# The second section sum of the first norm by matrix products from its rows, and another order of the first loads

## The chip, the core and the metric

One core of a Trainium2 chip runs the whole program. The metric is device time of one execution in microseconds (us), the median of three runs. The engines that matter here are TensorE (PE for its matmuls, PEld for its weight loads), VectorE (DVE), ScalarE (ACT) and the queue of SyncE (SP), which issues most DMA transfers. Each engine works through its own instructions in order and waits on semaphores.

## What is computed

The reference is a transformer block with two kinds of attention and a mixture of experts, followed by a second block with a short convolution and a gated feed-forward. All data are float32, the sequence has 1024 rows of 1024 features. Only its first lines matter here: the shift and scale of the first norm come out of a matrix product of one conditioning row, and the normed x is then projected.

```
mod = jax.nn.silu(c) @ w_ada[l] + b_ada[l]
shift1, scale1, gate1, shift2, scale2, gate2 = jnp.split(mod, 6, axis=-1)
h = rms_norm(x, norm1_g[l]) * (1.0 + scale1[:, None, :]) + shift1[:, None, :]
z = h @ w_in[l]
c_q, c_kv, k_pe, dq, dk, dv = jnp.split(z, offsets, axis=-1)
```

A **section** below is one sixth of that first product: 1024 columns of `w_ada`, 4 MB, weighted by silu(c) and summed over its 1024 rows. Section 0 gives shift1, section 1 gives scale1. Both are needed before the first projection can begin.

## The kernel before

All of this is at the start of the function `diff_attention`, in the first 60 us of the program. Features lie in eight blocks of 128 (KD = 8, P = 128), rows of x in eight tiles of 128 (NT = 8).

**The loads.** SP issues, in this order: the identity, the two conditioning rows c, the eight tiles of x (512 KB each, L326), the eight row groups of section 0 into eight slots of `m_sec` (512 KB each, L328), nine small transfers of gains and biases into `m_vrow` (L333), then the eight row groups of section 1 into the same slots (L337), each behind a wait for the sum that read the slot, then the latent weights as one transfer of 2 MB (L338) and the rope table (L339). ACT's queue issues four small broadcasts for lambda (L642) before ACT's first instruction.

**The norm of x.** For each tile n, ACT squares the row tile and sums it (L616), takes the root (L618), DVE takes the inverse (L852), ACT scales the tile (L622), PE transposes its eight blocks into PSUM (L386), and DVE (tiles 0 to 3, L856) or ACT (tiles 4 to 7, L627) copies them into `m_full`. After tile 4's transposes PE also transposes the two blocks of `m_vrow` (L507), and waits for their nine loads first.

**The section sums.** DVE multiplies each row group by its column of silu(c) and adds it to `m_acc`: one `tensor_scalar` (L864) and seven `scalar_tensor_tensor` (L867) for each section, 16 instructions in all. Those of section 0 stand between the inverses and copies of x, in an order written by hand. When a section's eight are done, PE sums `m_acc` over its 128 partitions with eight matmuls, each with a 128x128 block of `m_acc` as weights and one column of ones as the moving operand (L61, `sum_columns`). DVE adds the bias (L935), forms the norm's scale (L937), and then, block by block, applies scale and shift (L871). ACT and DVE split each block of h and of the latent weights into a high and a low part (L658, L660, L875, L879), and PE's first large product, the latents (L112), begins with block 0. From there on PE is fed all the time.

**The order.** No scheduler is at work: each engine's order is the order of the code.

Of the kernel before, what the change touches and what calls it, by code (L numbers as in the profile page):

```python
# [15 lines left out]
P = 128  # L16
T = 1024
D = 1024
# [110 lines left out]
def diff_attention(nc, g, a, h_t, h_at, jobs):  # L129
# [11 lines left out]
    with ExitStack() as ctx:  # L141
# [9 lines left out]
        names = ("ident_in c_in lam_in rows_in rows_clear cs_in lat_w_in x_in0 x_in1 x_in2 x_in3 x_in4 x_in5 x_in6 x_in7 "  # L151
                 "sec_in0 sec_in1 sec_in2 sec_in3 sec_in4 sec_in5 sec_in6 sec_in7 c_ready sq rt inv unit_done x_turned x_copied rows_turned vec_ready "
                 "part pcol_done mod_ready affine h_high h_low lw_high lw_low lam_prod lam_sum lam_exp lam_ready")
        (ident_in, c_in, lam_in, rows_in, rows_clear, cs_in, lat_w_in, x_in0, x_in1, x_in2, x_in3, x_in4, x_in5, x_in6, x_in7,
         sec_in0, sec_in1, sec_in2, sec_in3, sec_in4, sec_in5, sec_in6, sec_in7, c_ready, sq, rt, inv, unit_done, x_turned, x_copied, rows_turned,
         vec_ready, part, pcol_done, mod_ready, affine, h_high, h_low, lw_high, lw_low, lam_prod, lam_sum, lam_exp,
# [47 lines left out]
        acc = nc.alloc_sbuf_tensor_at("m_acc", [P, 2, D], F32, offset=e0_at)  # L204
# [10 lines left out]
        pcol = po[:, 0:2 * KD]  # L215
# [35 lines left out]
        with nc.Block(no_gpsimd_drain=True) as block:  # L251
# [50 lines left out]
            def _(sp):  # L302
# [35 lines left out]
                sp.dma_start(lat_raw_w[:], win[:, :, 0:4 * P]).then_inc(lat_w_in, 16)  # L338
# [32 lines left out]
            def _(pe):  # L371
# [137 lines left out]
                section(0)  # L509
                section(1)  # L510
# [29 lines left out]
            def _(act):  # L540
# [100 lines left out]
                for i, name in enumerate(("lambda_q1", "lambda_k1", "lambda_q2", "lambda_k2")):  # L641
                    act.dma_start(lamv[:, i, :], a[name][0].partition_broadcast(P)).then_inc(lam_in, 16)  # L642
# [100 lines left out]
            def _(dve):  # L743
# [114 lines left out]
                def add_section(t):  # L858
                    i, k = t // KD, t % KD
                    if t == 0:  # L860
                        dve.wait_ge(c_ready, 1)
                    dve.wait_ge(sec_in[k], 16 * (i + 1))
                    if k == 0:
                        dve.tensor_scalar(acc[:, i, :], sec[:, k, :], g.cond[:, 0, 0:1], None, ALU.mult).then_inc(part, 1)  # L864
                    else:
                        dve.wait_ge(part, t)
                        dve.scalar_tensor_tensor(out=acc[:, i, :], in0=sec[:, k, :], scalar=g.cond[:, 0, k:k + 1], in1=acc[:, i, :],  # L867
                                                 op0=ALU.mult, op1=ALU.add).then_inc(part, 1)
# [2777 lines left out]
```

## Time and profile before

| | us |
|---|---|
| median of 3 runs | 2595.19 |
| lowest, highest | 2594.18, 2595.61 |
| the profiled execution, as timed | 2594.44 |
| its span in the trace | 2592.8 |
| PE busy in the span | 2377.0 (92%) |
| DVE busy | 1729.1 (67%) |
| ACT busy | 1228.0 (47%) |
| granted TensorE clock, mean | 0.955 |

The span is what the trace covers; the timed execution is 1.6 us longer. A granted clock of 1.00 is TensorE's upper level (2.4 GHz), 0.50 its lower one (1.2 GHz). Busy shares are means over the whole span; the change sits in its first 2%, so the rows below are of that stretch, and of one other place where PE does the same kind of work.

### The profile page before, as it was taken

How to read it: one execution, taken by the hardware profiler on the slowest of the kernel's cores; microseconds unless marked ns; L12 is line 12 of the kernel's file. 1: busy time of each engine (PE TensorE's matmuls, PEld its weight loads, DVE VectorE, ACT ScalarE, POOL GpSimd, SP SyncE). 2: the span in 40 equal slices, each digit the busy share in tenths (PEclk: the TensorE clock that was granted, in tenths of full speed). 3: DMA queues.
4: the chain of work that ended last, by engine and by line, in shares of the span. 5: the costliest groups of instructions: out<-in, count | busy, mean ns of one | idle time of the engine just before them, and what ended most of it. 6: DMA issues, size and time to landing. Idle time of an engine off the chain costs nothing. (4 is left out here: it accounts for less than half of the span.)

```text
span 2592.8 us, 31607 instructions
## 1 busy us (share of the span) xinstructions
PE 2377.0 (92%) x10766; PEld 1908.7 (74%) x10766; DVE 1729.1 (67%) x1998; ACT 1228.0 (47%) x1643; POOL 491.1 (19%) x474
## 2 busy tenths in 40 slices
PE   5979987898897699999999679999999999999998
PEld 4767765677676588777877558887878888888886
DVE  6378886566585799999999666445357666653344
ACT  5237665556522477767676461111653333332322
POOL 0760000777000010000000200000013332311100
PEclk8989997899897799999999879999999999999999
DMA  6241121339364899999999844433323222244453
GB/s 247 73 142 43 47 68 37 106 91 350 108 200 164 295 398 399 398 399 398 399 398 399 324 168 138 118 118 125 103 66 89 87 83 73 93 155 153 150 174 111
DMA packets 266601, 485.31 MB, mean 187 GB/s; under 512 B 20161, under 2 KB 126094, under 8 KB 265998
## 3 DMA queue, kind: packets, MB, share of 16 engines
q1 hardware_dynamic: 232734, 364.37, 40.4%
q0 software_dynamic: 27440, 98.62, 11.3%
q10 hardware_dynamic: 6336, 21.11, 2.0%
q8 instruction: 57, 0.93, 0.1%
q14 instruction: 34, 0.28, 0.0%
HBM read 402.25 MB, written 76.55 MB: 185 GB/s over the span
## 5 line engine op out<-in xcount | busy, mean ns | idle before, releaser
L2195 DVE TENSOR_TENSOR e_w<-e_raw,e_w 128x1024 fp32r<-128x1024 f32 x384 | 442.3, 1219 | 45.1 <-ACT e_w L2259 44.7
L2259 ACT ACTIVATE e_w<-e_raw 128x1024 fp32r<-128x1024 f32 x384 | 376.5, 1050 | 174.7 <-PE e_pgu L112 143.6
L112 PE MATMUL e_pgu<-e_w,e_xt 128*128 128x512 f32 x1536 | 369.1, 397 | 10.6 <-DVE e_w L2195 5.3
L112 PEld LDWEIGHTS e_pgu<-e_w,e_xt 128*128 128x128 f32 x1536 | 286.1, 189 | 85.2 <-DVE e_w L2195 17.8
L112 PE MATMUL s_ps<-h,s_w 128*128 128x512 f32 x1152 | 268.3, 394 | 2.1 <-DVE h L2623 2.1
L112 PEld LDWEIGHTS s_ps<-h,s_w 128*128 128x128 f32 x1152 | 218.0, 190 | 48.5 <-DVE h L2623 2.3
L112 PE MATMUL w_ps<-w_out,w_ring 128*128 128x512 f32 x1056 | 245.5, 392 | 1.9 <-DVE w_ring L3275 1.9
L112 PE MATMUL w_ps<-y 128*128 128x512 f32 x1056 | 240.2, 389 | 1.4 <-DVE w_o_full L3440 1.0
L112 PEld LDWEIGHTS w_ps<-w_out,w_ring 128*128 128x128 f32 x1056 | 199.3, 189 | 45.0 <-DVE w_out L3282 2.3
L112 PEld LDWEIGHTS w_ps<-y 128*128 128x128 f32 x1056 | 198.0, 188 | 43.4 <-issue 1.4
L112 PE MATMUL w_ps<-y,w_ring 128*128 128x512 f32 x816 | 195.8, 398 | 3.3 <-ACT w_h L3071 3.0
L112 PE MATMUL e_py<-e_w,e_att 128*128 128x512 f32 x768 | 184.9, 397 | 3.7 <-DVE e_att L2212 3.7
L112 PEld LDWEIGHTS w_ps<-y,w_ring 128*128 128x128 f32 x816 | 154.1, 189 | 41.1 <-ACT w_h L3071 3.2
L112 PEld LDWEIGHTS e_py<-e_w,e_att 128*128 128x128 f32 x768 | 143.0, 189 | 33.2 <-issue 4.0
L3428 DVE TENSOR_TENSOR y<-w_o_full,y 128x1024 fp32r<-128x1024 f32 x44 | 53.9, 1225 | 143.6 <-ACT y L3212 143.6
L112 PE MATMUL ad_pj<-h,ad_w 128*128 128x512 f32 x504 | 127.2, 407 | 6.0 <-DVE ad_w L755 6.0
L3212 ACT ACTIVATE y<-w_o_full 128x1024 fp32r<-128x1024 f32 x44 | 46.6, 1060 | 161.4 <-PE w_ps L112 161.4
L112 PEld LDWEIGHTS ad_pj<-h,ad_w 128*128 128x128 f32 x504 | 94.9, 192 | 36.1 <-issue 7.6
L3078 ACT ACTIVATE w_ring<-w_h 128x512 fp32r<-128x512 f32 x80 | 50.3, 631 | 143.6 <-PE w_ps L112 132.7
L3275 DVE TENSOR_TENSOR w_ring<-w_raw,w_ring 128x512 fp32r<-128x512 f32 x76 | 88.3, 1189 | 26.2 <-ACT w_ring L3078 26.2
L2127 POOL COPY e_idx<-rows 128x1 uint32 x30 | 13.5, 449 | 463.2 <-PE e_px L2138 463.2
L112 PE MATMUL w_ps<-w_out,y 128*128 128x512 f32 x384 | 93.8, 404 | 6.5 <-DVE w_out L3257 6.3
(437 smaller groups left out, 3967.6 us busy)
## 6 DMA issues: line engine op xcount, KB each, us to landing
e_raw<-in_w_expert_gate_dram SPq DMA_DIRECT2D x128, 512.0 KB, 11.4
e_raw<-in_w_expert_up_dram SPq DMA_DIRECT2D x128, 512.0 KB, 10.5
e_raw<-in_w_expert_down_dram SPq DMA_DIRECT2D x128, 512.0 KB, 10.9
w_raw<-in_ffn_w_gate_up_dram SPq DMA_DIRECT2D x48, 512.0 KB, 6.2
w_o_full<-in_ffn_w_down_dram SPq DMA_DIRECT2D x44, 512.0 KB, 4.0
y_rows<-am_zrow SPq DMA_DIRECT2D x4, 4352.0 KB, 34.3
y_rows<-e_yo ACTq DMA_DIRECT2D x32, 512.0 KB, 6.3
section_rows<-in_ada_w_dram POOLq DMA_DIRECT2D x32, 512.0 KB, 3.9
```

The source lines that it names most:

```text
L112: o = pe.matmul(out, stat[i], mov[j], start=start and n == 0, stop=stop and n == 2)
L2127: pool.tensor_copy(idx[b][:], g.rows[:, ds(2 * i + b, 1)]).then_inc(idx_ready, 1)
L2195: dve.tensor_tensor(w[1][:, slot % CUT], raw[:, slot], w[0][:, slot % CUT].bitcast(F32), ALU.subtract).then_inc(low, 1)
L2259: act.activation(w[0][:, slot % CUT], raw[:, slot], ACT.Copy).then_inc(high, 1)
L3078: act.activation(ring[0][:, to], src, ACT.Copy).then_inc(high, 1)
L3212: act.activation(d_w[0][t % 2].rearrange("p (c n) -> p c n", c=2), d_raw[t % 2], ACT.Copy).then_inc(d_high, 1)
L3275: dve.tensor_tensor(ring[1][:, to], src, ring[0][:, to].bitcast(F32), ALU.subtract).then_inc(low, 1)
L3428: dve.tensor_tensor(d_w[1][t % 2].rearrange("p (c n) -> p c n", c=2), d_raw[t % 2], d_w[0][t % 2].rearrange("p (c n) -> p c n", c=2).bitca ...
```

## The change

Five things change, all in `diff_attention`:

1. Section 1 is no longer summed by DVE. For each row group t that has landed, PE does eight matmuls with a 128x128 block of the raw rows `m_sec` as weights and the column t of silu(c) as the moving operand, and writes one column each into PSUM (`section_piece`): 64 matmuls in place of eight. DVE's eight instructions on section 1 go; a reduction over the eight partial columns (from PSUM) and a second small addition come in their place. The eight matmuls on `m_acc` for section 0 stay.
2. SP issues x tiles 0 and 1 ahead of the identity and of c.
3. The four lambda broadcasts move from ACT's queue to SP's, behind section 0.
4. A root of one column is taken by ACT before the first square, which moves the load of the root's table there.
5. The latent weights come in eight transfers of 256 KB, each with a semaphore wait of its own, in place of one of 2 MB.

The core of the diff:

```
+                for n in range(2):
+                    sp.dma_start(x_rows[:, n, :], x_v[n]).then_inc(x_in[n], 16)
                 sp.dma_start(g.ident[:], a["const_ident"]).then_inc(ident_in, 16)
                 for i, c in enumerate((a["c"], a["c_2"])):
                     sp.dma_start(ct[:, i, :], c[0].rearrange("(p k) -> p k", k=KD)).then_inc(c_in, 16)
-                for n in range(NT):
+                for n in range(2, NT):
                     sp.dma_start(x_rows[:, n, :], x_v[n]).then_inc(x_in[n], 16)
                 for t in range(KD):
                     sp.dma_start(sec[:, t, :], sec_v[:, t, 0:D]).then_inc(sec_in[t], 16)
+                for i, name in enumerate(("lambda_q1", "lambda_k1", "lambda_q2", "lambda_k2")):
+                    sp.dma_start(lamv[:, i, :], a[name][0].partition_broadcast(P)).then_inc(lam_in, 16)
...
-                sp.dma_start(lat_raw_w[:], win[:, :, 0:4 * P]).then_inc(lat_w_in, 16)
+                for k in range(KD):
+                    sp.dma_start(lat_raw_w[:, k, :], win[:, k, 0:4 * P]).then_inc(x_in[k], 16)
...
-                def section(i):
-                    pe.wait_ge(part, KD * (i + 1))
-                    sum_columns(pe, pcol[:, i * KD:(i + 1) * KD], acc[:, i, :], g.ones).then_inc(pcol_done, 1)
+                def section_piece(t):
+                    pe.wait_ge(sec_in[t], 32)
+                    for j in range(KD):
+                        o = pe.matmul(pcols[:, t * KD + j:t * KD + j + 1], sec[:, t, j * P:(j + 1) * P], g.cond[:, 0, t:t + 1], start=True, stop=True)
+                    o.then_inc(pcol_done, 1)
...
-                section(0)
-                section(1)
+                pe.wait_ge(part, KD)
+                sum_columns(pe, pcol, acc, g.ones).then_inc(pcol_done, 1)
+                pe.wait_ge(c_ready, 1)
+                for t in range(KD):
+                    section_piece(t)
...
                 act.wait_ge(rows_clear, 2)
+                act.activation(little[:, 4, 5:6], g.eps[:], ACT.Sqrt)
                 square(0)
...
-                act.wait_ge(lat_w_in, 16)
                 for k in range(KD):
+                    act.wait_ge(x_in[k], 32)
                     act.activation(lat_w[0][:, k, :], lat_raw_w[:, k, :], ACT.Copy).then_inc(lw_high, 1)
...
-                for t in range(KD, 2 * KD):
-                    add_section(t)
-                dve.wait_ge(pcol_done, 2)
+                dve.wait_ge(pcol_done, 1)
                 dve.wait_ge(vec_ready, 1)
-                dve.tensor_tensor(g.mod[:, 0, :], pcol, g.col["first_b"], ALU.add).then_inc(mod_ready, 1)
+                dve.tensor_tensor(g.mod[:, 0, 0:KD], pcol, g.col["first_b"][:, 0:KD], ALU.add).then_inc(mod_part, 1)
+                dve.wait_ge(pcol_done, KD + 1)
+                dve.tensor_reduce(g.mod[:, 0, KD:], pcols.rearrange("p (t j) -> p j t", j=KD), AX_X, ALU.add).then_inc(mod_part, 1)
+                dve.wait_ge(mod_part, 2)
+                dve.tensor_tensor(g.mod[:, 0, KD:], g.mod[:, 0, KD:], g.col["first_b"][:, KD:], ALU.add).then_inc(mod_ready, 1)
```

**TensorE, from the last transposes of x to the first latents.** `m_acc` is DVE's running sum, `m_sec` the raw rows of the section, `m_lat_w` the latent weights. Before:

```order
3 L386 MATMUL ad_ps<-ident,m_x 128x128 x24
4 L61 MATMUL ad_po<-ones,m_acc 128x1 x16
5 L112 MATMUL ad_ps<-h_0,m_lat_w_69 128x512
6 L112 MATMUL ad_ps<-h_0,m_lat_w_70 128x512
7 L112 MATMUL ad_ps<-h_1,m_lat_w_69 128x512
```

The change:

```order
3 L391 MATMUL ad_ps<-ident,m_x 128x128 x24
4 L61 MATMUL ad_po<-ones,m_acc 128x1 x8
5 L397 MATMUL ad_pj<-cond,m_sec 128x1 x64
6 L112 MATMUL ad_ps<-h_0,m_lat_w_69 128x512
7 L112 MATMUL ad_ps<-h_0,m_lat_w_70 128x512
```

The 16 one-column matmuls between the transposes and the latents become 8 and 64.

**VectorE, from the end of section 0 to the first block of h.** Before:

```order
22 L867 SCALAR_TENSOR_TENSOR m_acc<-m_sec,cond,m_acc 128x1024 x3
23 L930 COPY vcol<-ad_ptr 128x256
24 L864 TENSOR_SCALAR m_acc<-m_sec,cond 128x1024
25 L867 SCALAR_TENSOR_TENSOR m_acc<-m_sec,cond,m_acc 128x1024 x7
26 L935 TENSOR_TENSOR mod<-ad_po,vcol 128x16
27 L937 SCALAR_TENSOR_TENSOR a_col<-mod,vcol 128x8
28 L871 TENSOR_SCALAR m_full<-m_full,a_col,mod 128x1024
```

The change:

```order
22 L874 SCALAR_TENSOR_TENSOR m_acc<-m_sec,cond,m_acc 128x1024 x3
23 L937 COPY vcol<-ad_ptr 128x256
24 L940 TENSOR_TENSOR mod<-ad_po,vcol 128x8
25 L942 TENSOR_REDUCE mod<-ad_pj 128x8
26 L944 TENSOR_TENSOR mod<-mod,vcol 128x8
27 L946 SCALAR_TENSOR_TENSOR a_col<-mod,vcol 128x8
28 L878 TENSOR_SCALAR m_full<-m_full,a_col,mod 128x1024
```

Eight instructions on 1024 columns are gone, and a reduction and one more addition on eight columns stand in their place.

**The queue of SyncE, from its first transfer to section 1.** Before:

```order
2 L322 DMA ident<-in_const_ident_dram 128x128
3 L324 DMA m_little<-in_c_dram 128x8 x2
4 L326 DMA m_x<-in_x_dram 128x1024 x8
5 L328 DMA m_sec<-in_w_ada_dram 128x1024 x8
6 L333 DMA m_vrow<-in_norm_g_dram 8x128 x2
```

The change:

```order
2 L323 DMA m_x<-in_x_dram 128x1024 x2
3 L324 DMA ident<-in_const_ident_dram 128x128
4 L326 DMA m_little<-in_c_dram 128x8 x2
5 L328 DMA m_x<-in_x_dram 128x1024 x6
6 L330 DMA m_sec<-in_w_ada_dram 128x1024 x8
7 L332 DMA m_lamv<-in_lambda_q_dram 128x64
8 L332 DMA m_lamv<-in_lambda_k_dram 128x64
```

Two tiles of x move to the front, c stands behind them, and the lambda broadcasts stand between section 0 and the small transfers into `m_vrow`.

## Rows read from the trace of the kernel before

**Rows 1.** Stretches of time: span, busy of PE, PEld, DVE, ACT, POOL, granted clock, DMA share, GB/s

```profile
34.50:44.50 10.00, 1.76 (x16) 1.68 (x16) 9.27 (x9) 2.31 (x3) 0.00 (x0) 0.61 0.98 352
44.50:49.00 4.50, 3.57 (x16) 3.48 (x16) 0.80 (x3) 0.63 (x1) 0.00 (x0) 0.50 0.42 167
49.00:60.00 11.00, 7.53 (x24) 6.11 (x25) 10.96 (x15) 7.59 (x10) 0.00 (x0) 0.63 0.01 2
60.00:110.00 50.00, 50.00 (x214) 38.00 (x213) 9.65 (x14) 12.86 (x17) 30.93 (x42) 1.00 0.24 66
```

**Rows 2.** Timeline of PE: start, us, operation, count, idle before and what ended it

```profile
24.45 1.97 PE L386 MATMUL ad_ps<-ident,m_x 128*128 128x128 f32 x8 [0.97 <-ACT m_x L622]
28.57 0.69 PE L507 MATMUL ad_ptr<-ident,m_vrow 128*128 128x128 f32 x2 [2.16 <-DMA m_vrow<-in_b_ada_dram]
29.05 3.62 PE L386 MATMUL ad_ps<-ident,m_x 128*128 128x128 f32 x16
33.12 1.14 PE L386 MATMUL ad_ps<-ident,m_x 128*128 128x128 f32 x8 [0.45 <-ACT m_x L622]
34.32 1.95 PE L61 MATMUL ad_po<-ones,m_acc 128*128 128x1 f32 x16
45.03 3.57 PE L61 MATMUL ad_po<-ones,m_acc 128*128 128x1 f32 x16 [8.77 <-DVE m_acc L867]
52.47 5.16 PE L112 MATMUL ad_ps<-h,m_lat_w 128*128 128x512 f32 x12 [3.87 <-DVE h L875]
...
60.21 2.88 PE L112 MATMUL ad_ps<-h,m_lat_w 128*128 128x512 f32 x12
```

**Rows 3.** Timeline of DVE around the section sums

```profile
29.49 0.16 DVE L852 RECIPROCAL m_little<-m_little 128x1 f32<-128x1 f32 x1 [0.78 <-ACT m_little L618]
...
29.95 0.34 DVE L926 TENSOR_REDUCE m_little<-m_lamp 128x1 f32<-128x64 f32 x2
30.21 4.05 DVE L867 SCALAR_TENSOR_TENSOR m_acc<-m_sec,cond,m_acc 128x1024 f32<-128x1024 f32 x3
...
35.36 9.61 DVE L867 SCALAR_TENSOR_TENSOR m_acc<-m_sec,cond,m_acc 128x1024 f32<-128x1024 f32 x7
48.64 0.17 DVE L935 TENSOR_TENSOR mod<-ad_po,vcol 128x16 f32<-128x16 f32 x1 [3.66 <-PE ad_po L61]
```

**Rows 4.** Timeline of ACT: the start, and the last tiles of x

```profile
4.72 0.22 ACT L644 ACTIVATE cond<-m_little 128x16 f32<-128x16 f32 x1 [0.69 <-DMA m_little<-in_c_dram]
8.69 1.06 ACT L616 ACTIVATE ad_e<-m_x 128x1024 f32<-128x1024 f32 x1 [3.75 <-DMA m_x<-in_x_dram]
...
9.85 1.28 ACT L618 ACT_TABLE_LOAD   x1
11.15 0.29 ACT L618 ACTIVATE m_little<-m_little,eps 128x1 f32<-128x1 f32 x1
...
31.00 1.02 ACT L627 ACTIVATE m_full<-ad_ps 128x1024 f32<-128x1024 f32 x1 [0.51 <-PE ad_ps L386]
31.92 1.14 ACT L622 ACTIVATE m_x<-m_x,m_little 128x1024 f32<-128x1024 f32 x1
```

**Rows 5.** Timeline of SP's queue: issue times of transfers

```profile
0.85 0.39 SPq L322 DMA_DIRECT2D ident<-in_const_ident_dram  x1
1.29 0.90 SPq L324 DMA_DIRECT2D m_little<-in_c_dram  x2
2.23 5.56 SPq L326 DMA_DIRECT2D m_x<-in_x_dram  x8
```

**Rows 6.** All instructions of line 61: durations in ns, first and last start

```profile
L61 PEld LDWEIGHTS s_ps<-ones,section_rows x32: 287/333/333, 1471.2 to 1477.8; 128*128 128x128 f32 x32
```

**Rows 7.** Stretches around fall and rise of the clock, and of line 61's later run

```profile
36.60:36.80 0.20, 0.00 (x0) 0.00 (x0) 0.10 (x2) 0.19 (x2) 0.00 (x0) 0.68 0.77 266
...
1472.00:1473.00 1.00, 1.00 (x7) 1.00 (x6) 0.00 (x0) 0.00 (x0) 0.69 (x2) 0.50 0.02 8
...
1476.00:1477.00 1.00, 1.00 (x7) 1.00 (x6) 0.00 (x0) 0.00 (x0) 0.70 (x2) 0.50 0.93 315
```

More of the change, by code:

```diff
@@ L150, in diff_attention @@
         w_in, part_in = (w_in0, w_in1), (part_in0, part_in1)
-        names = ("ident_in c_in lam_in rows_in rows_clear cs_in lat_w_in x_in0 x_in1 x_in2 x_in3 x_in4 x_in5 x_in6 x_in7 "
+        names = ("ident_in c_in lam_in rows_in rows_clear cs_in x_in0 x_in1 x_in2 x_in3 x_in4 x_in5 x_in6 x_in7 "
                  "sec_in0 sec_in1 sec_in2 sec_in3 sec_in4 sec_in5 sec_in6 sec_in7 c_ready sq rt inv unit_done x_turned x_copied rows_turned vec_ready "
-                 "part pcol_done mod_ready affine h_high h_low lw_high lw_low lam_prod lam_sum lam_exp lam_ready")
-        (ident_in, c_in, lam_in, rows_in, rows_clear, cs_in, lat_w_in, x_in0, x_in1, x_in2, x_in3, x_in4, x_in5, x_in6, x_in7,
+                 "part pcol_done mod_part mod_ready affine h_high h_low lw_high lw_low lam_prod lam_sum lam_exp lam_ready")
+        (ident_in, c_in, lam_in, rows_in, rows_clear, cs_in, x_in0, x_in1, x_in2, x_in3, x_in4, x_in5, x_in6, x_in7,
          sec_in0, sec_in1, sec_in2, sec_in3, sec_in4, sec_in5, sec_in6, sec_in7, c_ready, sq, rt, inv, unit_done, x_turned, x_copied, rows_turned,
-         vec_ready, part, pcol_done, mod_ready, affine, h_high, h_low, lw_high, lw_low, lam_prod, lam_sum, lam_exp,
+         vec_ready, part, pcol_done, mod_part, mod_ready, affine, h_high, h_low, lw_high, lw_low, lam_prod, lam_sum, lam_exp,
          lam_ready) = sems(nc, g, " ".join("m_" + s for s in names.split()))
@@ L203, in diff_attention @@
         sec = nc.alloc_sbuf_tensor_at("m_sec", [P, KD, D], F32, offset=h_at[0])
-        acc = nc.alloc_sbuf_tensor_at("m_acc", [P, 2, D], F32, offset=e0_at)
+        acc = nc.alloc_sbuf_tensor_at("m_acc", [P, D], F32, offset=e0_at)
         lat_raw_w = nc.alloc_sbuf_tensor_at("m_lat_raw_w", [P, KD, 4 * P], F32, offset=odd_at)
@@ L214, in diff_attention @@
         rows_t = ptr[:, 0:2, :]
-        pcol = po[:, 0:2 * KD]
+        pcol, pcols = po[:, 0:KD], pj[:, 0:KD * KD]
         col_rows = [[("norm1_g", a["norm1_g"], 8), ("norm2_g", a["norm2_g"], 8), ("q_g", a["q_a_norm_g"], 2),
@@ L639, in latent_square @@
                     act.activation(lsq[:, c, :], lraw[:, c, :], ACT.Square).then_inc(squared, 1)
-                for i, name in enumerate(("lambda_q1", "lambda_k1", "lambda_q2", "lambda_k2")):
-                    act.dma_start(lamv[:, i, :], a[name][0].partition_broadcast(P)).then_inc(lam_in, 16)
                 act.wait_ge(c_in, 32)
@@ L856, in copy_x, with add_section @@
                     dve.tensor_copy(full[:, :, n * P:(n + 1) * P], ps[:, n % 2, :].rearrange("p (k q) -> p k q", q=P)).then_inc(x_copied, 1)
-                def add_section(t):
-                    i, k = t // KD, t % KD
-                    if t == 0:
+                def add_section(k):
+                    dve.wait_ge(sec_in[k], 16)
+                    if k == 0:
                         dve.wait_ge(c_ready, 1)
-                    dve.wait_ge(sec_in[k], 16 * (i + 1))
-                    if k == 0:
-                        dve.tensor_scalar(acc[:, i, :], sec[:, k, :], g.cond[:, 0, 0:1], None, ALU.mult).then_inc(part, 1)
-                    else:
-                        dve.wait_ge(part, t)
-                        dve.scalar_tensor_tensor(out=acc[:, i, :], in0=sec[:, k, :], scalar=g.cond[:, 0, k:k + 1], in1=acc[:, i, :],
+                        dve.tensor_scalar(acc[:], sec[:, k, :], g.cond[:, 0, 0:1], None, ALU.mult).then_inc(part, 1)
+                    else:
+                        dve.wait_ge(part, k)
+                        dve.scalar_tensor_tensor(out=acc[:], in0=sec[:, k, :], scalar=g.cond[:, 0, k:k + 1], in1=acc[:],
                                                  op0=ALU.mult, op1=ALU.add).then_inc(part, 1)
```

## The prediction

> **What bounds the kernel now.** I read the stretches of time first, then the timelines of PE, DVE and ACT, since every number of this change lies before 53 us. From 60 us on PE is busy without a gap at the upper clock [rows 1]: what delays the first latents delays everything behind them, and I found no later work that does not hang on them. So the whole question is when the latents start: 52.47 before [rows 2].
>
> Reading back from there: the latents wait for DVE's first block of h; that follows the norm's scale, which follows L935 at 48.64; L935 had waited 3.66 us for PE's sum over partitions, 45.03 to 48.60 [rows 2, 3]; and PE had waited 8.77 us for DVE's adds on section 1, seven of which took 35.36 to 44.97 [rows 2, 3]. Between 34.5 and 44.5 DVE is busy 9.27 of 10.00 us, PE 1.76 [rows 1]. That is the stretch the change attacks: DVE bound, PE idle.
>
> One more thing is to be seen in PE's rows: the same work has two prices. Eight transposes took 1.97 us at 24.45 and 1.14 at 33.12; the sum over partitions took 1.95 us at 34.32 and 3.57 at 45.03 [rows 2]. The granted clock is 1.00 (2.4 GHz) at 34.32, falls at about 36.7 and reads 0.50 (1.2 GHz) in the stretch 44.5 to 49 [rows 1, 7]. (Before 33 the durations say the lower level.)
>
> **What the change takes away.** DVE's eight adds of section 1: 0.75 us (the first ends about 35.3) and 9.61 for the other seven [rows 3]. All of it lay on the path. PE's second sum of 16 records, 3.57 us, goes too [rows 2]. Together the path loses what lies between the start of section 0's sum at 34.32 and 48.60, that is 14.3 us.
>
> **What it puts there.** 64 matmuls of one column, with raw rows as weights. In float32 a matmul of this kind stands as two records: the sum of eight is x16 in the timeline [rows 2]. So PE now has (8 + 64) x 2 = 144 records behind its last transpose, in place of 16, and the first projection stands behind them. At the upper clock a record costs 1.95/16 = 0.122 us, at the lower one the starts of 32 records run from 1471.2 to 1477.8, 6.6/31 = 0.213 us each [rows 2, 6]. All 144 at the upper level are 17.6 us, all at the lower 30.7. Either is more than the 14.3 us that were there: **DVE's chain was already shorter than PE's replacement of it.** The pieces could only win if they ran earlier, beside DVE's work on section 0; but in PE's order they stand behind section 0's sum, which waits for DVE's eighth add. The rows of section 1 themselves are no bound: a transfer into a slot is issued once section 0's add has read it, so the last is under way by the time PE begins, and PE needs at least 16 x 0.122 = 1.95 us for each group.
>
> **Which clock.** This is the one choice that matters. The 32 records at 1471 are the same instruction with the same shapes, back to back for almost 7 us, and the clock reads 0.50 in each stretch of them, the first to the last [rows 6, 7]. And at 34.32 the run began high, PE had no gap until 36.27, and the clock fell at 36.7 all the same, 2.4 us after the last transposes [rows 2, 7]. Both rows say that such a run neither raises the clock nor holds it. I take the fall 2.4 us after section 0's sum begins, as before: 16 records in 1.95 us, 3 more in the other 0.4, and 125 left at 0.213, 26.6 us, with 0.2 for the tail of the last.
>
> The Trainium skill, page "TensorE: Matmul & The Clock Gate", Part 1, says the opposite for a busy engine: the lower level is the default, and activity releases it. Taken at its word, a PE kept busy with 144 records in a row would be at the upper level; the sum would be 17.6 in place of 29.2. The 1471 rows disagree, since 7 us of gapless records changed nothing. The same page, section "LDWEIGHTS", prices a weight load of 128 columns at 128/1.2 = 107 ns; 144 of those would be an estimated 15.4 us. This trace has 0.122 and 0.213 with the clock, so the page's price holds at best at the upper level.
>
> **The start.** When does section 0's sum begin? Three edits move it. (a) Tile 0 of x is issued 1.4 us earlier, at 0.85 in place of 2.23 [rows 5]. (b) c is issued behind tile 1: two tiles at 5.56/8 = 0.7 us each and 0.39 for the identity put it at about 2.6 in place of 1.29 [rows 5]. Its landing took 3.4 us before and that of x tile 0 6.4 (8.69 less 2.23) [rows 4, 5], so c lands at 6.1 to 9.1. ACT waits for c first, then does 0.22 (silu), 1.28 (table) and 0.29 (the new root), and squares only then: at 7.9 to 10.9, where it squared at 8.69 [rows 4]. (c) The table load, 1.28 us between first square and first root [rows 4], is no longer there: the first root comes 1.2 us after the square starts, at 9.1 to 12.1 in place of 11.15. I take the middle, 0.6 us earlier. ACT and DVE hardly idle from there to 34, so this carries on. But at 28.57 PE waits for the small rows in `m_vrow`, and both the 16 transposes behind that wait and ACT's copy at 31.00 hang on it [rows 2, 4]. Those transfers stand in SP's queue behind all of x and section 0: they gain up to the 1.4 us of (a) and lose what the four lambda broadcasts ahead of them take, which no row prices; below nothing is excluded, 1.4 us would undo the gain. Again about 0.6 earlier, with -1.4 and +0.4 as ends. DVE's wait for lambda was long covered before the change; it is due at 29.5 [rows 3], a little behind the same small rows, and I cost it at nothing; if that cover is gone, section 0 ends that much later. So the sum begins at **33.7** (32.9 to 34.7).
>
> **The rest.** DVE: the first addition is hidden under PE's pieces; the reduction stands in the way, 0.2 us from the pair of reductions that took 0.34 [rows 3]. The eight latent transfers add seven issues of some 0.4 us on SP, behind section 1's, and are needed only at 63; nothing waits for them, and ACT's first weight block is split while PE works. With the single transfer the cover would be the same. The norm's scale, first block and split are unchanged: 3.87 us from PE's end to the latents [rows 2]. The latents again begin at the lower level, as before: twelve records 5.16 us at 52.47, 2.88 at 60.21 [rows 2].
>
> **Sum.** PE ends at 33.7 + 1.95 + 0.4 + 26.6 + 0.2 = 62.85, before 48.60: +14.25. With the reduction +14.45; latents start at 66.9. The profiled execution's span becomes 2592.8 + 14.4 = 2607.2 (timed 2594.44 + 14.4 = 2608.8). The median of the runs shown is 0.75 above that execution: 2595.19 + 14.4 = **2609.6**.
>
> **The rivals.**
> *The clock stays high through the pieces.* For it: PE is busy all the way and comes out of a run of transposes; the skill's rule above. Against it: rows 6 and 7. PE would end at 33.7 + 17.6 = 51.3, +2.7, with the reduction +2.9; and the latents might start at the upper level and save up to 5.16 - 2.88 = 2.3. Median 2595.8 to 2598.1, no measurable loss. It decides at 0.213 against 0.122 for each record. 12%.
> *The clock is high for about half of the pieces*, since they arrive on another phase of the chip's looking. Nothing shows a rise inside a one-column run; +5 to +11, 2600 to 2606. 6%.
> *The new order of the queue hurts too.* c late, or the small rows late by the lambda broadcasts: a start at 34.7 or later, and transposes with gaps so that the clock never rises: 144 x 0.213 = 30.7, end at 65.6, +17.2. Median 2612.4. 12%.
> *The lead is carried in full and the clock stays high,* so the kernel is faster: 32.9 + 17.6 = 50.5, +2.1 with the reduction, less 2.3: 0.2 us faster. To be 5.2 us faster, PE would have to do 144 records in some 9 us, 0.06 each; no row is near. 2%.
> *The forecast* gets the rest, 68%.
>
> **How the numbers follow.** About 0.2%, 5.2 us, is what a measurement can tell from no change. Slower by more: forecast, queue rival and the half-high case, 86%. Within: 12%. Faster: 2%. Round the forecast I allow the start -0.8 to +1.0, the moment of the fall (1 us more at the upper level saves 0.8; none at all costs 1.8), and where the rise falls in the latents, 1 us either way: 2606 to 2613.5. The range reaches down into the half-high case: 2604 to 2614.
>
> **What would show it.** In PE's timeline after the change: one run of 128 one-column records from about 36 to 63, 0.213 us apart, granted clock 0.50 for nearly all of it; DVE idle for some 28 us with PE's one-column matmuls as releaser; latents at about 67; everything from there on shifted as a block. Wrong would be: records 0.12 apart with the clock at 1.00 (the first rival); a gap in that run ended by a transfer of `m_sec`; section 0's sum starting outside 32.9 to 34.7; or later stages that give some of it back.

## The result

| | median us | range | runs |
|---|---|---|---|
| before | 2595.19 | 2594.18 to 2597.65 | 5 |
| the change | 2608.08 | 2605.16 to 2608.64 | 5 |

The ratio is 1.0045 (95% interval 1.003 to 1.006): the change is slower, by 12.9 us. Forecast were 2609.6, and 2604 to 2614 as the range. The profiled execution of the changed kernel has a span of 2606.6 us, 13.8 more than before.

The timeline of PE in the changed kernel (start, us, operation, count, idle before and what ended it) answers to [rows 2]:

```profile
30.12 0.69 PE L514 MATMUL ad_ptr<-ident,m_vrow 128*128 128x128 f32 x2 [5.59 <-DMA m_vrow<-in_b_ada_dram]
30.61 3.39 PE L391 MATMUL ad_ps<-ident,m_x 128*128 128x128 f32 x16
34.67 1.09 PE L391 MATMUL ad_ps<-ident,m_x 128*128 128x128 f32 x8 [0.67 <-ACT m_x L632]
35.60 2.10 PE L61 MATMUL ad_po<-ones,m_acc 128*128 128x1 f32 x16
37.56 27.45 PE L397 MATMUL ad_pj<-cond,m_sec 128*128 128x1 f32 x128
69.12 5.46 PE L112 MATMUL ad_ps<-h,m_lat_w 128*128 128x512 f32 x12 [4.12 <-DVE h L882]
```

What DVE summed in 10.4 us now takes PE 27.45, in one run without a gap: no wait stands in brackets behind L397. Divided by the 128 records, 27.45 us are 0.214 for each. The latents start at 69.12, where they started at 52.47 [rows 2].

DVE's timeline, against [rows 3]:

```profile
27.61 0.16 DVE L861 RECIPROCAL m_little<-m_little 128x1 f32<-128x1 f32 x1 [0.79 <-ACT m_little L628]
28.39 0.36 DVE L930 TENSOR_TENSOR m_lamp<-m_lamv 128x64 f32<-128x64 f32 x2 [0.62 <-DMA m_lamv<-in_lambda_k_dram]
...
29.05 4.05 DVE L874 SCALAR_TENSOR_TENSOR m_acc<-m_sec,cond,m_acc 128x1024 f32<-128x1024 f32 x3
33.02 0.42 DVE L937 COPY vcol<-ad_ptr 128x256 f32<-128x256 f32 x1
37.73 0.17 DVE L940 TENSOR_TENSOR mod<-ad_po,vcol 128x8 f32<-128x8 f32 x1 [4.30 <-PE ad_po L61]
65.04 0.23 DVE L942 TENSOR_REDUCE mod<-ad_pj 128x8 f32<-128x64 f32 x1 [27.14 <-PE ad_pj L397]
```

DVE ends section 0 at 33.0, 1.2 us earlier than before, and then has nothing to do for 31 us but one small addition: its 27.14 us of idle time are ended by PE's one-column matmuls.

The stretches of time (us; busy of PE, PEld, DVE, ACT, POOL; granted clock; DMA share; GB/s) show the clock, as [rows 7] did before:

```profile
36.00:37.00 1.00, 1.00 (x11) 1.00 (x11) 0.00 (x0) 0.98 (x2) 0.00 (x0) 1.00 1.00 340
37.00:38.00 1.00, 1.00 (x7) 1.00 (x7) 0.17 (x1) 1.00 (x1) 0.00 (x0) 0.52 0.99 365
38.00:39.00 1.00, 1.00 (x6) 1.00 (x7) 0.00 (x0) 0.33 (x2) 0.00 (x0) 0.50 1.03 367
...
63.00:64.00 1.00, 1.00 (x6) 1.00 (x6) 0.00 (x0) 0.00 (x0) 0.00 (x0) 0.50 0.00 0
```

PE is busy for all of each microsecond, and the clock goes from 1.00 to 0.50 at 37.0 and stays there. The count in brackets is what an engineer should look at: 11 records at the upper level, 6 to 7 at the lower. It takes in the records that reach over an edge of the stretch, so it is not the rate: by their starts the records stand 0.107 us apart at the upper level (`wide_first` below) and 0.213 at the lower, 9.3 and 4.7 in a microsecond.

ACT's start, against [rows 4]:

```profile
6.47 0.21 ACT L652 ACTIVATE cond<-m_little 128x16 f32<-128x16 f32 x1 [4.33 <-DMA m_little<-in_c_dram]
6.70 1.28 ACT L654 ACT_TABLE_LOAD   x1
...
8.11 1.04 ACT L626 ACTIVATE ad_e<-m_x 128x1024 f32<-128x1024 f32 x1
...
9.27 0.29 ACT L628 ACTIVATE m_little<-m_little,eps 128x1 f32<-128x1 f32 x1
```

ACT waits for c and not for x; the first square starts at 8.11 in place of 8.69, and with the table already loaded the first root at 9.27 in place of 11.15. So the start edits give ACT 1.9 us. PE gets none of it: it waits 5.59 us for the small rows, to 30.12.

### The profile page after: what moved, and what is told of

It reads as the page before. It is cut to its first block and busy times, and to the rows that moved or that the text cites. A ratio compares the mean times of both kernels' runs of the same rounds, so it can differ in the third digit from the quotient of the medians.

```text
span 2606.6 us, 31826 instructions
## 1 busy us (share of the span) xinstructions
PE 2396.1 (92%) x10878; PEld 1929.3 (74%) x10878; DVE 1720.7 (66%) x1992; ACT 1227.8 (47%) x1644; POOL 490.7 (19%) x474
## 5 line engine op out<-in xcount | busy, mean ns | idle before, releaser
L112 PE MATMUL e_pgu<-e_w,e_xt 128*128 128x512 f32 x1536 | 369.6, 397 | 10.6 <-DVE e_w L2204 5.4
L112 PEld LDWEIGHTS e_pgu<-e_w,e_xt 128*128 128x128 f32 x1536 | 286.4, 189 | 85.4 <-DVE e_w L2204 17.8
L112 PE MATMUL s_ps<-h,s_w 128*128 128x512 f32 x1152 | 268.3, 394 | 2.1 <-DVE h L2632 2.1
L112 PEld LDWEIGHTS s_ps<-h,s_w 128*128 128x128 f32 x1152 | 218.0, 190 | 48.5 <-DVE h L2632 2.3
L112 PE MATMUL w_ps<-w_out,w_ring 128*128 128x512 f32 x1056 | 245.5, 392 | 1.9 <-DVE w_ring L3284 1.9
L112 PE MATMUL w_ps<-y 128*128 128x512 f32 x1056 | 240.2, 389 | 1.4 <-DVE w_o_full L3449 1.0
L112 PEld LDWEIGHTS w_ps<-w_out,w_ring 128*128 128x128 f32 x1056 | 199.3, 189 | 44.9 <-DVE w_out L3291 2.2
L112 PEld LDWEIGHTS w_ps<-y 128*128 128x128 f32 x1056 | 198.0, 188 | 43.4 <-issue 1.4
L112 PE MATMUL w_ps<-y,w_ring 128*128 128x512 f32 x816 | 195.9, 398 | 3.3 <-ACT w_h L3080 3.0
L112 PE MATMUL e_py<-e_w,e_att 128*128 128x512 f32 x768 | 184.9, 397 | 3.7 <-DVE e_att L2221 3.7
L112 PEld LDWEIGHTS w_ps<-y,w_ring 128*128 128x128 f32 x816 | 154.1, 189 | 41.1 <-ACT w_h L3080 3.2
L112 PEld LDWEIGHTS e_py<-e_w,e_att 128*128 128x128 f32 x768 | 143.0, 189 | 33.2 <-issue 3.9
L112 PE MATMUL ad_pj<-h,ad_w 128*128 128x512 f32 x504 | 128.0, 409 | 5.9 <-DVE ad_w L764 5.9
L112 PEld LDWEIGHTS ad_pj<-h,ad_w 128*128 128x128 f32 x504 | 95.4, 193 | 36.3 <-issue 7.6
L112 PE MATMUL w_ps<-w_out,y 128*128 128x512 f32 x384 | 93.9, 404 | 6.5 <-DVE w_out L3266 6.3
```

What stands on the lines that cost most here:

```text
L112: o = pe.matmul(out, stat[i], mov[j], start=start and n == 0, stop=stop and n == 2)
```

## Experiments

Medians are of two executions for `wide_first`, four or five for the others over 2600 us, ten or eleven for the rest, against executions of the kernel before on the same chip. The results of added work that nobody reads are left unused; no experiment leaves out a part of the computation. "Latents" is the start of the first L112 group in PE's timeline, from one execution of each kernel; it is 52.47 in the trace of before. How much one execution can be off is seen in PE's second sum, up to which `delay16` and `delay16_again` (below) are the kernel before: it starts at 45.03 in the trace of before, at 44.23 and 44.73 in theirs. So differences of latents under 0.8 us say little.

| kernel | latents | median | before, same chip | ratio (95%) |
|---|---|---|---|---|
| the change | 69.12 | 2608.08 | 2595.19 | 1.0045 (1.003 to 1.006) |
| start_edits_only | 51.65 | 2591.0 | 2592.59 | 0.9995 (0.9985 to 1.0004) |
| section_on_pe_only | 67.77 | 2604.82 | 2592.59 | 1.0045 (1.0028 to 1.0061) |
| lambda_back | 67.49 | 2610.33 | 2592.59 | 1.0066 (1.0049 to 1.0083) |
| wide_between | 95.1 | 2631.55 | 2592.59 | 1.0122 (1.0076 to 1.0167) |
| wide_first | 74.15 | 2611.93 | 2594.28 | 1.0067 (1.0049 to 1.0086) |
| split_4_4 | 57.86 | 2596.37 | 2594.28 | 1.0009 (1.0000 to 1.0019) |
| split_1_7_rows_late | 49.55 | 2589.32 | 2594.28 | 0.9987 (0.9978 to 0.9996) |
| split_0_8_rows_late | 50.82 | 2591.57 | 2592.24 | 0.9995 (0.9986 to 1.0005) |
| delay16 | 69.17 | 2611.88 | 2594.28 | 1.0066 (1.0050 to 1.0081) |

### The main part undone, and the main part alone

`start_edits_only` is the changed kernel with section 1 back on DVE:

```
-                for t in range(KD):
-                    section_piece(t)
+                pe.wait_ge(part, 2 * KD)
+                sum_columns(pe, pcols, acc[:, 1, :], g.ones).then_inc(pcol_done, 1)
...
+                for t in range(KD, 2 * KD):
+                    add_section(t)
```

> The change without its main part: DVE again sums all of section 1, the other edits stay. My theory (the loss is the 64 matmuls at the lower clock, the start edits are worth about a microsecond on DVE's side): DVE ends section 0 at about 33.0 as in the changed kernel, section 1 at 43.8, latents start at 51.3 in place of 52.47, median about 2594. Rival (the start edits themselves cost, since the small rows land at 30.1 in place of 28.6 and the last transposes end at 35.8): latents at 53.5 to 54, median 2596 to 2597.

The latents start at 51.65, 0.8 us before those of the kernel before. That is within what one execution can be off, and as a time it can't be told from none (1.6 us, interval across 1). DVE ended its last add at 44.1 in place of 44.97. The rival falls: here too PE waited for the small rows, until 29.67, but nothing on the path hung on it. What did hang on the new order is DVE's wait for lambda: 1.08 us here, ahead of the last adds of section 0, where the kernel before has none.

`section_on_pe_only` is the kernel before with edit 1 of the change and none of the others.

> The kernel before with its section 1 moved to PE and nothing else. My theory: section 0's sum begins at 34.3 as before, the 128 records run at 0.213 us each almost from the start, PE ends at about 63.6, latents at 67.8 (+15.3), median 2607.5 to 2610. Rival (part of the loss needs the new order of loads): latents before 66 and median below 2606.

```profile
34.30 2.05 PE L61 MATMUL ad_po<-ones,m_acc 128*128 128x1 f32 x16
36.21 27.45 PE L392 MATMUL ad_pj<-cond,m_sec 128*128 128x1 f32 x128
67.77 5.46 PE L112 MATMUL ad_ps<-h,m_lat_w 128*128 128x512 f32 x12 [4.11 <-DVE h L878]
```

Start and latents came as expected (34.30 and 67.77, +15.3); the median, +12.2 at 2604.82, is below the 2607.5 to 2610 expected, and half of the rival (a median below 2606) came true, though its other half (latents before 66) did not. Why the end is less late than the latents is taken up under the pure delay below. With the two kernels together: the whole loss comes from edit 1. What the other edits are worth is not settled: 0.8 us with DVE as the bound, and with PE as the bound anything from a loss of 1.35 us to a gain of 2.6 (latents at 69.12 and, run again, 65.14, against 67.77 here).

### Is it the clock?

`wide_between` adds two products of 512 columns to each group of eight:

```
                         o = pe.matmul(pcols[:, t * KD + j:t * KD + j + 1], sec[:, t, j * P:(j + 1) * P], g.cond[:, 0, t:t + 1], start=True, stop=True)
+                        if j % 4 == 0:
+                            pe.matmul(ptr[:, 4:8, :], g.ones[:], sec[:, t, 0:HALF], start=True, stop=True)
```

> The changed kernel with two added products of 512 columns (float32, results not used) in each of the eight groups on PE. My theory (a one-column record costs 0.213 or 0.122 us by the clock alone, and the clock is low because PE does only one-column work): the clock reads 1.00 through most of the run, the one-column records stand 0.12 apart, a wide record takes 0.43; PE's run ends at 66 to 70 although it has 32 more records of 512 columns. Rival (the raw rows as weights are slow by themselves, or the clock has nothing to do with it): one-column records stay 0.21 apart, wide ones come on top, the run ends at 78 to 92.

In the profiled execution my expectation fell. The clock had dropped at 35.6, ahead of the first wide product at 36.66, and stayed down for the whole run although over half of PE's time went to wide matmuls:

```profile
40.08 2.05 PE L399 MATMUL ad_ptr<-m_sec,ones 128*128 128x512 f32 x2
41.92 1.71 PE L397 MATMUL ad_pj<-cond,m_sec 128*128 128x1 f32 x8
```

```profile
50.00:60.00 10.00, 10.00 (x31) 6.90 (x30) 0.00 (x0) 0.00 (x0) 0.00 (x0) 0.50 0.00 0
```

(PE's timeline, and one of five equal stretches of ten microseconds, all with 0.50.) Of every period, four one-column products and a wide one, the wide one has 1.84 us and the others 1.57. The one-column records stood at 0.213 as before, the added work came on top, and the latents started at 95.1. So this trace gives no high clock to test the price with.

But it is one execution of four. Three took 2630.56 to 2634.59 us, the fourth 2609.93, 22.6 less than the median of the three, with a mean granted clock of 0.956 where they had 0.949 to 0.951. No trace of it was kept. An estimate: with the clock at 1.00 all through, the run would have 128 x 0.107 and 32 x 0.44 us, 27.8 in place of the 54.8 from 36.2 to 91.0, 27 us less. So in that execution the clock was most likely up for most of the run, as I had expected. The same program stays low in one execution and most likely not in another, and the trace can't be read as showing that this mixture never raises the clock or holds it.

`wide_first` puts ten such products ahead of the 64, in place of between them:

```
                 pe.wait_ge(c_ready, 1)
+                pe.wait_ge(sec_in[0], 32)
+                for _ in range(10):
+                    pe.matmul(ptr[:, 4:8, :], g.ones[:], sec[:, 0, 0:HALF], start=True, stop=True)
                 for t in range(KD):
                     section_piece(t)
```

> The changed kernel with ten products of 512 columns (results not used) ahead of the 64 one-column ones, only to have the clock high when these begin. My theory (the price of a one-column record with raw rows as weights is the clock's, and such a run can't hold the clock): the wide products raise it to 1.00; the first one-column records are 0.107 us apart; after 2 to 4 us the clock falls to 0.50 without any gap on PE and the records go to 0.213; the 128 take 25 to 26 us. Rival (the clock stays high once it is high and PE has no gap): 0.107 throughout, the 128 take 13.7 us.

```profile
36.12 8.83 PE L521 MATMUL ad_ptr<-m_sec,ones 128*128 128x512 f32 x20
44.78 25.24 PE L397 MATMUL ad_pj<-cond,m_sec 128*128 128x1 f32 x128
```

```profile
43.00:44.00 1.00, 1.00 (x4) 0.45 (x3) 0.00 (x0) 0.00 (x0) 0.00 (x0) 1.00 1.03 410
44.80:45.80 1.00, 1.00 (x11) 1.00 (x10) 0.00 (x0) 0.00 (x0) 0.00 (x0) 1.00 0.33 131
45.80:46.80 1.00, 1.00 (x11) 1.00 (x11) 0.00 (x0) 0.00 (x0) 0.00 (x0) 1.00 0.04 16
46.80:47.80 1.00, 1.00 (x8) 1.00 (x7) 0.00 (x0) 0.00 (x0) 0.00 (x0) 0.61 0.00 0
47.80:48.80 1.00, 1.00 (x7) 1.00 (x6) 0.00 (x0) 0.00 (x0) 0.00 (x0) 0.50 0.00 0
```

This is the clean look. The clock was already up when the wide products began, and ten of them in a row hold it at 1.00 (20 records in 8.83 us, 0.44 each). The first one-column records then run at the upper level with raw rows as weights: 19 of them start between 44.8 and 46.7, 0.107 us apart. 2.2 us after the first the clock falls to 0.50 with PE busy throughout, and the counts of 11 become 6 to 7. The run of 128 takes 25.24 us, inside the 25 to 26 expected. If s is the time spent high and 0.107 the price there, 128 records take s + (128 - s/0.107) x 0.213, which gives 25.2 for s = 2.1. The rival, a clock that stays up once it is up, would have had 13.7. The price of a record is the clock's, shown by the same instructions at both levels in one run, and in this run they didn't hold it.

### How many records

`split_4_4` gives PE four row groups and DVE the other four, and PE sums DVE's part as well (`NPE` is 4; the changed loops are those above with `range(NPE)` on PE and groups NPE to 7 on DVE).

> The changed kernel with section 1 shared: PE takes four row groups from the raw rows (64 records), DVE adds up the other four beside it, and PE then sums DVE's partial result (16 records more). My theory (0.213 us for each one-column record at the lower clock, nothing else): PE's run after section 0's sum is 80 records in place of 128, 48 x 0.213 = 10.2 us shorter than in the changed kernel; latents at 58.4 to 59.3 if section 0's sum starts at 35.1 to 35.6; median about 2598. Rival (part of the 27 us is a wait of the pieces for their rows' transfers, or DVE is slowed by PE reading the same rows): PE's run shortens by less than 8 us, with gaps, or DVE's adds take over 1.4 us each.

```profile
35.17 1.84 PE L61 MATMUL ad_po<-ones,m_acc 128*128 128x1 f32 x16
36.88 13.47 PE L398 MATMUL ad_pj<-cond,m_sec 128*128 128x1 f32 x64
50.21 3.55 PE L61 MATMUL ad_pj<-ones,m_acc 128*128 128x1 f32 x16
57.86 4.52 PE L112 MATMUL ad_ps<-h,m_lat_w 128*128 128x512 f32 x12 [4.09 <-DVE h L888]
```

Half the records, half the time: 13.47 against 27.45. The latents at 57.86 and the median of 2596.37 are a little better than the 58.4 to 59.3 and 2598 expected. The latents are 11.3 us before those of the changed kernel, of which 10.4 are the shorter run (27.45 less 13.47 and 3.55) and 0.4 an earlier start. DVE's adds stayed as long as before (4.06 for three; 4.05 in [rows 3]), so reading the same rows from both engines cost nothing that shows. DVE did wait for its rows here, 2.28 and 0.52 us, but it was done at 40.6 and PE took its part at 50.2. The median is within 0.1% of before.

### The queue of the first loads

`lambda_back` is the changed kernel with the four lambda broadcasts on ACT's queue again:

```
-                for i, name in enumerate(("lambda_q1", "lambda_k1", "lambda_q2", "lambda_k2")):
-                    sp.dma_start(lamv[:, i, :], a[name][0].partition_broadcast(P)).then_inc(lam_in, 16)
...
+                for i, name in enumerate(("lambda_q1", "lambda_k1", "lambda_q2", "lambda_k2")):
+                    act.dma_start(lamv[:, i, :], a[name][0].partition_broadcast(P)).then_inc(lam_in, 16)
                 act.wait_ge(c_in, 32)
```

> The changed kernel with the four lambda broadcasts back on ACT's queue. My theory (these broadcasts ahead of the small rows hold up PE): the small rows land at 27.5 to 28.5 in place of 30.1, section 0's sum begins at 33.5 to 34.2 in place of 35.6, latents at 67.2 to 67.8 in place of 69.12. Rival (the rows land late because x and section 0 come in another order): the wait stays at 30, latents stay at 69.

This came out mixed. The small rows did land early, 28.35, and the latents at 67.49 lie in the expected range, but section 0's sum began at 35.59 all the same, since something else was late:

```profile
10.01 0.21 ACT L652 ACTIVATE cond<-m_little 128x16 f32<-128x16 f32 x1 [5.98 <-DMA m_little<-in_c_dram]
```

```profile
28.35 0.69 PE L512 MATMUL ad_ptr<-ident,m_vrow 128*128 128x128 f32 x2 [0.27 <-DMA m_vrow<-in_b_ada_dram]
...
31.83 3.92 PE L389 MATMUL ad_ps<-ident,m_x 128*128 128x128 f32 x16 [1.08 <-ACT m_x L630]
35.59 2.14 PE L61 MATMUL ad_po<-ones,m_acc 128*128 128x1 f32 x16
37.60 25.78 PE L395 MATMUL ad_pj<-cond,m_sec 128*128 128x1 f32 x128
```

(ACT's first instruction after the table load, and PE's timeline.) With the broadcasts beside it at the start, c landed at 10.0 in place of 6.5, and the whole norm of x ran late by as much. So moving lambda away from the start is what lets x go first; without it section 0's sum begins 1.3 us later than with the old order of the loads (34.30 in `section_on_pe_only`). The latents at 67.49 are earlier than the profiled 69.12 for the clock's sake alone: here it fell at 39.4, 3.8 us after section 0's sum began, and the run was 25.78 long. That they fell into the expected range is luck.

Why are the small rows late with the broadcasts ahead of them? SP's queue has part of it. In the changed kernel the four broadcasts take the queue from 11.10 to 15.46, and the last small transfer is issued at 19.31; here and in the kernel before it is issued at 16.70 and 16.65. But the landing doesn't follow the issue: `after_again` (below) issues it at 19.61 and has it at 28.57. What decides the other 1.5 us stays open.

### A pure delay, and where 3 us went

The latents of the profiled execution are 16.65 us late, its span only 13.8, the median 12.9. Are 3 to 4 us given back later? `delay16` is the kernel before with an idle wait made of 14 additions ahead of L937:

```
+                for i in range(14):
+                    dve.tensor_tensor(acc[:, 0, :], sec[:, 0, :], sec[:, 0, :], ALU.add).then_inc(part, 1)
+                    dve.wait_ge(part, 2 * KD + i + 1)
```

> The kernel before with 14 idle additions on DVE (some 1.2 us each) put ahead of the norm's scale and nothing else changed, so that the latents start about 17 us late. My theory (everything behind the latents hangs on them; the 3 us by which the changed kernel's trace makes up ground between 370 and 460 us are low-clock stretches that the one trace of before happened to have): the whole delay carries to the end, median 16 to 18 us above before. Rival (later stages absorb some 3 us of any delay): median 13 to 14.5 us above before.

The delay came through in full: latents at 69.17 (+16.7), median +17.6. The changed kernel has the same delay at the latents in its profile but a smaller one at the end, so both ran again side by side.

> The changed kernel once more, beside the delayed one on the same chip. In the traces so far its latents start 16.65 us late, those of the delayed kernel 16.7, but the medians stood 12.9 and 17.6 above before. Theory A (scatter of the low-clock stretches in the attention, nothing of the change): the two kernels' medians now lie within 2 us of each other. Theory B (the changed kernel gives some 4 us back in its later stages): it is again 3 to 5 us below the delayed one.

> The delayed kernel once more, beside the changed one. Theory A: within 2 us of it. Theory B: 3 to 5 us above it.

| kernel | latents | span | median | before, same chip | ratio (95%) |
|---|---|---|---|---|---|
| after_again | 65.14 | 2604.4 | 2606.37 | 2592.24 | 1.0052 (1.0039 to 1.0066) |
| delay16_again | 69.66 | 2610.9 | 2612.62 | 2592.24 | 1.0073 (1.0060 to 1.0087) |

The medians are 6.3 us apart, which is neither theory's number, but the traces say where this begins: at the latents already, 4.5 us. PE's timeline in `after_again`:

```profile
28.57 0.69 PE L514 MATMUL ad_ptr<-ident,m_vrow 128*128 128x128 f32 x2 [4.14 <-DMA m_vrow<-in_b_ada_dram]
...
34.04 1.84 PE L61 MATMUL ad_po<-ones,m_acc 128*128 128x1 f32 x16
35.75 25.28 PE L397 MATMUL ad_pj<-cond,m_sec 128*128 128x1 f32 x128
65.14 4.72 PE L112 MATMUL ad_ps<-h,m_lat_w 128*128 128x512 f32 x12 [4.12 <-DVE h L882]
```

The same program starts its latents at 69.12 in one execution and at 65.14 in another. Here the small rows land 1.55 us earlier, and the clock falls at 38.1, 4.1 us after section 0's sum began, and not 1.4, so the run is 2.2 us shorter. The first profile caught a late one; the delayed kernel had 69.17 and 69.66. That accounts for most of the gap between the two kernels.

The other open number, 2.9 us between the latents and the end in the changed kernel's first trace, can be followed along PE's timeline. Lateness against the trace of before, in us:

| trace | latents | first L448 on `ad_odd` (231.94 before) | first L112 on `mf_w` (401.75 before) | first L112 on `e_w` (869.49 before) | span |
|---|---|---|---|---|---|
| the change | +16.7 | +17.0 | +14.2 | +13.0 | +13.8 |
| section_on_pe_only | +15.3 | +15.9 | +13.1 | +13.0 | +12.9 |
| delay16 | +16.7 | +17.0 | +14.0 | +16.4 | +17.1 |
| start_edits_only | -0.8 | +0.3 | -2.7 | -0.7 | -3.5 |
| after_again | +12.7 | +11.8 | +11.7 | +12.1 | +11.6 |

The 3 us go between 232 and 402 us, and `start_edits_only`, which has no delay to make up, gains the same 3.0 there. So it is no absorbing of a delay. The stretches show what differs, the clock (before, the change, `delay16`, `after_again`):

```profile
370.00:460.00 90.00, 65.33 (x283) 47.19 (x284) 52.36 (x74) 44.48 (x63) 1.59 (x3) 0.79 0.12 41
370.00:460.00 90.00, 65.52 (x340) 47.87 (x339) 67.11 (x94) 55.87 (x77) 1.07 (x2) 0.91 0.16 56
370.00:460.00 90.00, 65.56 (x340) 47.82 (x339) 67.12 (x94) 55.86 (x77) 1.07 (x2) 0.91 0.16 57
370.00:460.00 90.00, 66.94 (x314) 48.37 (x311) 62.76 (x86) 51.92 (x72) 1.07 (x2) 0.82 0.16 56
```

The traces of before and of `after_again` had more of the lower clock here (0.79 and 0.82 against 0.91), and `after_again` keeps its lateness. By 869 `delay16` has 2.4 of the 3 us of lateness again and `start_edits_only` 2.0; the change and `section_on_pe_only` don't. So where the stretches at the lower clock fall most likely moves a trace by some 3 us either way, whatever the kernel. It is read from the traces and not tested, and why they fall where they do stays open. The median of `delay16_again` is 20.4 us above before for a delay of 17.2 at the latents: the delay comes through, within that scatter.

### PE takes one row group, and the small rows are turned last

Two thoughts make one: PE's time is worth using only while DVE is the longer of the two, and PE should not wait for the small rows among x. `split_1_7_rows_late` keeps the start edits, gives PE one row group and DVE seven, and turns the small rows after the last tile of x. One more edit goes with it, and also into `split_0_8_rows_late`: DVE copies the turned rows (0.42 us) behind its adds on section 1, where `start_edits_only` has the copy ahead of them.

```
-                    if n == 4:
+                    if n == NT - 1:
                         pe.wait_ge(rows_in, 16 * 9)
```

> The best mixture that the rows so far suggest: PE takes one row group of section 1 from its raw rows, DVE the other seven, and PE turns the small rows after the last tile of x in place of after the fifth. My theory: DVE ends section 0 at 33.2, section 1 at 42.3 to 42.6, PE is idle by then, its last sum ends at 46.1, latents at 50.1 against 52.47 before and 51.65 with the start edits alone; median 2.4 us (0.09%) below before. Rival (it gives nothing: PE is late with its piece, or the late transposes hold up section 0's sum): latents at 51.5 or later, no difference.

```profile
32.91 1.95 PE L61 MATMUL ad_po<-ones,m_acc 128*128 128x1 f32 x16 [0.67 <-DVE m_acc L880]
34.71 2.97 PE L398 MATMUL ad_pj<-cond,m_sec 128*128 128x1 f32 x16
41.91 3.57 PE L61 MATMUL ad_pj<-ones,m_acc 128*128 128x1 f32 x16 [4.23 <-DVE m_acc L880]
49.55 4.33 PE L112 MATMUL ad_ps<-h,m_lat_w 128*128 128x512 f32 x12 [4.07 <-DVE h L888]
```

Latents at 49.55, 2.9 us before those of the kernel before; the median is 5.0 below (2.4 expected), ratio 0.9987 with an interval of 0.9978 to 0.9996. So in this one comparison it is faster than before by a very small amount; the trace backs 2.9 us of it. PE waits for DVE again (4.23 us), so this is the right side of the balance. `split_0_8_rows_late` leaves PE's group out:

> The start edits with section 1 wholly on DVE and the small rows turned last: what the one row group on PE is worth. My theory: DVE's eighth add ends 1.4 us later than with seven, latents at 50.8 to 51.2 against 49.55 with one group on PE; median 1.4 us above that kernel and about 1.5 below before. Rival (PE's group gives nothing): latents at 49.6.

Latents at 50.82: PE's one group is worth 1.3 us, one add of DVE, as expected. Their ratios, 0.9987 and 0.9995, have intervals that overlap, and alone would prove nothing.

That PE's late turning of the small rows gives anything is not shown. `split_0_8_rows_late` starts its latents 0.8 us before `start_edits_only`, and DVE has all of that: its wait for lambda was 0.61 us in place of 1.08, and the copy of the turned rows no longer stands ahead of the adds. In both fast kernels DVE's chain is the path, and lambda holds it up, in `split_1_7_rows_late` by 0.98 us:

```profile
28.14 0.36 DVE L936 TENSOR_TENSOR m_lamp<-m_lamv 128x64 f32<-128x64 f32 x2 [0.98 <-DMA m_lamv<-in_lambda_k_dram]
```

An estimate from this row: DVE's work on lambda behind its adds would bring the latents up to 1 us forward.

## Why the prediction was right, point by point

**The bound and the rest of the program.** Right: what delays the latents delays the end. delay16 shows it without anything else being changed, to within the 3 us of scatter.

**The count of records.** Right: 128, in one gapless run, with DVE idle as its customer.

**The lower price and the choice of clock.** Right: 0.213 forecast, 27.45/128 = 0.214 measured, at a granted clock of 0.50. The two rows of before that I chose by were a run that never rose and a fall 0.4 us after PE's last one-column record (36.27, then 36.7). Neither shows a fall while PE is busy; that step was inferred, and it held: the clock falls under a busy PE in the changed kernel, and in wide_first behind a clock just held high. The fall came 1.4 to 4.1 us after section 0's sum began in the seven traces in which PE's pieces follow it at once (2.4 forecast; the step allowed for 3.4, where 4.1 was needed). What the forecast left out is that a short run goes at the level it finds: two other runs of line 61 in the trace of before, 16 records each at 1701.6 and 1768.6, had a clock of 1.00 throughout. The rule of the Trainium skill's page "TensorE: Matmul & The Clock Gate", Part 1, that activity releases the lower clock, taken at its word for any busy engine, fails here: 27 us without a gap released nothing.

**The upper price.** Mis-sized: 0.122 came from 1.95/16, which has the tail of the last record in it. By their starts the records of wide_first stand 0.107 apart at the upper level. The Trainium skill's page "TensorE: Matmul & The Clock Gate", section "LDWEIGHTS", takes the columns divided by 1.2 for a weight load, 107 ns for 128. The spacing of the records, each with its load, agrees at the upper level, and is twice that at the lower. So the first rival would have come out at 33.7 + 15.4 = 49.1, barely later than before. In the forecast itself it changes 0.6 us, three more of the records in the first 2.35 us.

**The start.** Wrong in the profiled trace: section 0's sum began at 35.60, outside 32.9 to 34.7. The step that failed is the landing of the small rows, which I put 0.6 us earlier with 0.4 later as the worst. It was 1.55 us later (30.12 against 28.57). In the six traces with this order of the queue where PE waits for these rows it was 28.57, 28.75, 28.93, 29.67, 29.69 and 30.12: later on the whole, and scattered. With the old order four traces have 28.54 to 28.59. The step said that no row prices the four broadcasts ahead of them. The trace of before did have a row near it: on ACT's queue their issues went from 0.85 to 2.71, 1.9 us, which alone is more than the 1.4 gained. On SP's queue in the changed kernel they took 4.4, and the last small transfer was issued at 19.31 in place of 16.65, 2.7 us later and not 1.4 earlier. ACT's part of the same step was too cautious, 0.6 us for what measured 1.9: c landed at 6.47, near the early end of 6.1 to 9.1.

**DVE's wait for lambda.** I cost it at nothing; it took 0.62 us in the trace of after, ahead of a stretch in which DVE was 1.2 us early, and cost nothing there. Where DVE is the bound it costs: 1.08 us in start_edits_only, 0.98 in split_1_7_rows_late.

**The end.** 14.4 forecast, 12.9 measured in the first runs and 14.1 in the second. In the profiled execution two errors met: the start came 1.9 us later than forecast, and 2.9 us of the lateness were gone at the end, most likely because the trace of before had more of the lower clock between 370 and 460 us. The forecast had named "later stages that give some of it back" as a sign of being wrong; the sign was there in that trace, and start_edits_only shows that it was not the delay that was given back. So the closeness of the median is partly luck, and the range held because it was made for a scatter of several microseconds, not because each step was exact. The rival of a late queue put the latents 17.2 us late, and the profiled ones, 16.65 us late, are nearer to that than to the 14.45 of the forecast; the second trace, 12.7, and both medians are not.

## What to carry to other kernels

Price a move between engines by the count of the records it makes on the new engine at the clock it will have there, against the chain that it removes: eight adds of 1.3 us on an engine with nothing better to do can be cheaper than 64 small matmuls on an idle one. If both can do it, share it so that both end together. And look for a run of the same instruction elsewhere in the trace, one as long as the run that you plan: the 32 records at 1471 us had the price of this case, two shorter runs had half of it. Last, when a trace and a median differ by a few microseconds, lay two traces of one kernel side by side before looking for a cause in the change.

## What the runs showed of the hardware

- In runs of one-column float32 matmuls the clock fell while PE was busy without a gap: 2.2 us after wide products that had held it at 1.00 (wide_first), and 1.4 to 4.1 us after section 0's sum began elsewhere.
- One such record took 0.107 us at a granted clock of 1.00 and 0.213 at 0.50, start to start.
- One-column products with a 512-column one between every four of them stayed at 0.50 for 50 us in one execution of wide_between, though ten wide ones in a row kept the clock at 1.00; another execution of the same program was 22.6 us shorter, most likely with the clock up.
- The landing of nine small transfers behind the four broadcasts varied by 1.6 us between traces with the same order of loads (28.57 to 30.12), in the four traces with the old order by 0.05 (28.54 to 28.59). c's varied by 0.3 (6.3 to 6.6), except with the broadcasts beside it (10.0).
- Four broadcasts took the issuing queue 1.9 us at the start of the program (ACT's) and 4.4 behind 16 transfers of 512 KB (SP's).
